# A decoder layer on eight cores: second tile of x sent for earlier, two weight pieces later, its root and scaling moved ahead

## The chip, the cores and the metric

The kernel runs on the 8 cores of one Trainium2 chip. Each core takes one prompt sequence of 2048 tokens and 16 decode rows; the cores exchange nothing. The metric is the device time in microseconds of the slowest core, as the median of several executions.

## The reference

One layer of a hybrid decoder, D = 1024, sequence 2048, batch 8. What matters is the start: the RMS norm of x and the first products with `w_in`.

```python
def _rmsnorm(x, g):
    xf = x.astype(jnp.float32)
    y = xf * lax.rsqrt(jnp.mean(xf * xf, axis=-1, keepdims=True) + EPS)
    return (y * g.astype(jnp.float32)).astype(x.dtype)

u = _rmsnorm(h, g_norm)
z = u @ w_in.astype(u.dtype)           # 1024 x 5120
a_val, a_glu, a_gate, b_x, b_gate = ...  # five slices of z, 1024 wide
v = a_val * jax.nn.sigmoid(a_glu)
v, new_a = _causal_dwconv(v, buf_a, w_dw_a, b_dw_a)      # width 31
v = jax.nn.silu(_layernorm(v, ln_g, ln_b)) * jax.nn.silu(a_gate)
xb, new_b = _causal_dwconv(b_x, buf_b, w_conv_b, b_conv_b)  # width 4
yb, h_last = _rglru(xb, h0, w_r, b_r, w_i, b_i, lam)
yb = yb * jax.nn.silu(b_gate)
h = h + jnp.concatenate([v, yb], axis=-1) @ w_out
h = h + (p @ w_pe) * jax.nn.sigmoid(h @ w_pg)
y = _rmsnorm(h, g_final)
```

## The kernel before

Channels lie on the 128 partitions, tokens along the free dimension, in four tiles of 512 tokens (NT = 4, TN = 512). x comes in as `xf[t]`, 8 blocks of 128x512 in float32, 2 MB a tile, sent for in two halves of four blocks; a row of a half is 8 KB. `w_in` is cut into 40 pieces of 128x1024; each is cast to bf16 on its way (512 KB read, 256 KB written) into a ring of 8 buffers. The order of the pieces is 0, 8, 1, 9, ...: a unit (c, nt), product of column block c of `a_val` and `a_glu` with token tile nt, needs pieces c and 8 + c. The first two loaded serve the units (0, nt), the third and fourth the units (1, nt).

All orders are written out by hand, one program for each engine, and semaphores tie them together.

- SP (`sp`, L1362 on) issues the constants, both halves of x0, the small `xs` and `blk32`, then waits for the first weight piece to land (L1368) and issues the six halves of x1, x2 and x3 (L1371) in a row. Its next wait belongs to the convolution, after 60 us.
- POOL (`pool`) waits for the first half of x0, issues pieces 0 and 1 (`cast`, L1182), clears two small buffers, issues pieces 2 and 3 and the identity (L1263). Then come its share of the sums of squares (`add_sq`, L1204 to L1208) for x1, the small matrices `diag_b(0)` (L1198), the same adds for x2, `cast(4)` and so on.
- ACT squares the blocks of a tile (`sq_x`, L659), takes the root (`root_x`, L666 and L668: Ln and Exp, with a first dummy Ln at L664 that brings the table in early) and the tanh of a unit (`tanh_glu`, L694).
- DVE adds squares (`add_sq`, L900), scales x to `uT` in bf16 (`uT_scale`, L894, eight blocks), and multiplies value and gate of a unit (`glu`, L929).
- PE sums squares over channels with a matrix of ones (`xstat(t)`: L403 waits for POOL's adds, L405 and L406 for DVE's), and makes the units with `a_pair` (L587 value, L589 gate, 16 products of 128x512, one after the other by block; the units (0, nt) wait for each block of `uT`). Its order is `xstat(0)`, `a_pair(0, 0)`, `xstat(1)`, `a_pair(1, 0)`, `a_pair(0, 1)`, `xstat(2)`, `a_pair(1, 1)`, `a_pair(0, 2)`, `xstat(3)`, `a_pair(1, 2)`, `a_pair(0, 3)`, `a_pair(1, 3)`. `a_pair` waits for both its pieces before it begins.
- PSUM banks are taken in turn from seven; a bank is taken again once its last reader is done (`bank_free`: a value product is done when `glu` has counted up `v_v`, a gate product when `tanh_glu` has counted up `a_th`). The value product of (0, 0) and the gate product of (0, 1) fall on the same bank.

Behind these units PE goes through 32 steps of convolutions, gates and recurrence, then the output projections.

Of the kernel before, what the change touches and what calls it, by code (L numbers as in the profile page):

```python
# [86 lines left out]
def build_nc():  # L87
# [171 lines left out]
    def vcol(i, c):  # L259
        return vecs_sb[:, i, c:c + 1]  # L260
# [4 lines left out]
    def bc(ap8):  # L265
        return ap8.unsqueeze(2).to_broadcast([128, 8, NS])
# [4 lines left out]
    def bcs(ap16):  # L271
        return ap16.unsqueeze(1).to_broadcast([128, 8, NS])

    def rq(ap):
        return ap.rearrange("p (r q) -> p r q", r=4)
# [29 lines left out]
    with ExitStack() as es:  # L305
# [3 lines left out]
        def sems(n, name):  # L309
            return [sem(f"{name}{i}") for i in range(n)]  # L310
# [3 lines left out]
        d_x0 = sems(2, "d_x0_")  # L314
        d_x = sems(8, "d_x")
# [25 lines left out]
        def slot_of(n):  # L341
            return ring[n % RING]

        def piece_in(n):
            return d_cast[n % RING], 16 * (n // RING + 1)
# [306 lines left out]
        def _(act):  # L652
            def sq_x(t):
                if t >= 2:
                    act.wait_ge(e_xs, t - 1)
                for kc in range(8):
                    if kc % 4 == 0:
                        act.wait_ge(d_x0[kc // 4] if t == 0 else d_x[2 * t + kc // 4], 16)
                    act.activation(out=xsq[t % 2][kc][:], in_=xf[t][:, kc, :], func=AF.Square).then_inc(a_sqx, 1)  # L659

            def root_x(t):
                ps = bank_of[("x", t)]
                if t >= 1:
                    act.activation(out=xsqs[:, 0, 0:1], in_=ones32[:, 0:1], func=AF.Ln)  # L664
                act.wait_ge(e_xs, t + 1)
                act.activation(out=ps[:], in_=ps[:], func=AF.Ln, scale=1.0 / D, bias=EPS).then_inc(a_lnx, 1)  # L666
                act.wait_ge(a_lnx, t + 1)
                act.activation(out=ps[:], in_=ps[:], func=AF.Exp, scale=-0.5).then_inc(a_rbx, 1)  # L668

            def root_xs():  # L670
                ps = bank_of[("xs",)]
                act.wait_ge(e_smp, E_S["xs"])
                act.activation(out=ps[:, 0:NS], in_=ps[:, 0:NS], func=AF.Ln, scale=1.0 / D, bias=EPS).then_inc(a_smp, 1)
                act.wait_ge(a_smp, A_S["lnx"])
                act.activation(out=rbs[:], in_=ps[:, 0:NS], func=AF.Exp, scale=-0.5).then_inc(a_smp, 1)
# [13 lines left out]
            def tanh_glu(c, nt):  # L689
                k = A_NO[(c, nt)]  # L690
                act.wait_ge(e_ag, k + 1)
                if k >= 2:
                    act.wait_ge(v_v, k - 1)
                act.activation(out=th[k % 2][:], in_=bank_of[("ag", c, nt)][:], func=AF.Tanh, scale=0.5).then_inc(a_th, 1)  # L694
# [88 lines left out]
            act.wait_ge(d_xs, 16)  # L783
            act.activation(out=xsqs[:], in_=xs[:], func=AF.Square).then_inc(a_smp, 1)
            root_x(0)
            sq_x(1)
            root_xs()
            tanh_glu(0, 0)
            root_x(1)
            sq_x(2)  # L790
            tanh_glu(1, 0)
            tanh_glu(0, 1)
            root_x(2)
            sq_x(3)
            tanh_glu(1, 1)
# [94 lines left out]
        def _(dve):  # L890
            def uT_scale(t, kcs):
                dve.wait_ge(a_rbx, t + 1)
                for kc in kcs:
                    dve.scalar_tensor_tensor(out=uT[:, kc, t * TN:(t + 1) * TN], in0=xf[t][:, kc, :], scalar=vcol(V_GN, kc),  # L894
                                             in1=bank_of[("x", t)][:], op0=ALU.mult, op1=ALU.mult).then_inc(v_uT, 1)

            def add_sq(t, j):
                q = xsq[t % 2]
                dve.wait_ge(a_sqx, 8 * t + j + 2)
                dve.tensor_tensor(out=q[j][:], in0=q[j][:], in1=q[j + 1][:], op=ALU.add).then_inc(v_xadd, 1)  # L900

            def uT_scale_s():
                dve.wait_ge(d_xs, 16)
                dve.tensor_tensor(out=uts[:], in0=xs[:], in1=bc(vecs_sb[:, V_GN, :]), op=ALU.mult).then_inc(v_smp, 1)
                dve.wait_ge(a_smp, A_S["rbx"])
                dve.wait_ge(v_smp, V_S["ut"])
                dve.tensor_tensor(out=uTs[:], in0=uts[:], in1=bcs(rbs[:]), op=ALU.mult).then_inc(v_smp, 1)
# [10 lines left out]
            def glu(c, nt):  # L918
                k = A_NO[(c, nt)]
                ps = bank_of[("av", c, nt)]  # L920
                dve.wait_ge(a_th, k + 1)
                dve.wait_ge(e_av, k + 1)
                if nt == 3:
                    dve.scalar_tensor_tensor(out=stA[:, c, :].rearrange("p (r q) -> p r q", r=4), in0=rq(th[k % 2][:])[:, :, 120:128],
                                             scalar=1.0, in1=rq(ps[:])[:, :, 120:128], op0=ALU.add, op1=ALU.mult).then_inc(v_stA, 1)
                if nt == 0 and c >= 2:
                    for g in range(4):
                        dve.wait_ge(d_vI[g], 16 * (c - 1))
                dve.scalar_tensor_tensor(out=vch[c % 2][:, :, nt * 128:(nt + 1) * 128], in0=rq(th[k % 2][:]), scalar=1.0, in1=rq(ps[:]),  # L929
                                         op0=ALU.add, op1=ALU.mult).then_inc(v_v, 1)  # L930
# [98 lines left out]
            add_sq(1, 4)  # L1029
            add_sq(1, 6)  # L1030
            uT_scale_s()
            glu(0, 0)
            uT_scale(1, range(8))
            add_sq(2, 4)
            add_sq(2, 6)
            glu(1, 0)
            glu(0, 1)
            uT_scale(2, range(8))
            add_sq(3, 4)
# [138 lines left out]
        def _(pool):  # L1178
            def cast(n):
                if n >= RING:  # L1180
                    pool.wait_ge(e_sz, DONE_NO[PIECES[n - RING]] + 1)
                pool.dma_start(out=slot_of(n)[:], in_=w_in[PIECES[n]]).then_inc(d_cast[n % RING], 16)  # L1182
# [75 lines left out]
            cast(1)  # L1258
            pool.memset(bxt[:, 0:3], 0.0).then_inc(p_zero, 1)
            pool.memset(vI[:, :, 0:8], 0.0).then_inc(p_zero, 1)  # L1260
            cast(2)
            cast(3)
            pool.dma_start(out=identb[:], in_=ident).then_inc(d_id, 16)  # L1263
# [76 lines left out]
        def _(sp):  # L1340
# [24 lines left out]
                             in_=xT_p[:, xcols(4 * k, 0, 4)].rearrange("p (k s) -> p k s", k=4)).then_inc(d_x0[k], 16)  # L1365
            sp.dma_start(out=flat(xs), in_=xT_s).then_inc(d_xs, 16)
            sp.dma_start(out=blk32[:], in_=blk).then_inc(d_blk, 16)
            sp.wait_ge(*piece_in(0))  # L1368
            for t in range(1, NT):
                for hf in range(2):  # L1370
                    sp.dma_start(out=xf[t][:, 4 * hf:4 * hf + 4, :],  # L1371
# [126 lines left out]
```

## Time and profile before

| | |
|---|---|
| median of 3 runs | 678.0 us (677.07 to 679.38) |
| profiled execution | 678.25 us |
| span of its slowest core (core 1) | 676.7 us |
| spans of all cores | 667.4 to 676.7 us |
| mean granted TensorE clock, core 1 | 0.974 |
| PE busy | 612.4 us (91%) |
| DVE, ACT, POOL busy | 427.2, 369.2, 175.0 us |
| PE in the chain that ended last | 72% of the span |
| x in that chain | 2% of the span |

The profiled execution is a single one, read on its slowest core; 1.55 us of it lie outside the span. PE is busy in nearly all 40 slices of the page but the first two and those around 440 to 520 us. An engine's idle time matters only where the chain passes through it. In the rows, L12 is line 12 of the kernel, SPq and PEq are the sequencers of SP and PE, q0 is the DMA queue filled by GpSimd (POOL) and q1 the one filled by SP. What x1 is in the text is `xf[1]`.

### The profile page before, as it was taken

The numbers are of one execution on the slowest core, as the hardware profiler recorded it, in microseconds if no ns is written. First come the engines' busy times: TensorE is split into PE (matmuls) and PEld (weight loads), VectorE is DVE, ScalarE is ACT, GpSimd is POOL, SyncE is SP. The second block draws the span as 40 slices with busy tenths as digits, with TensorE's granted clock in tenths as the row PEclk, the third lists the DMA queues.
The fourth block names the chain that finished last, engine by engine and source line by source line (L and its number), as shares of the span: only waits on it lengthen the run. The fifth ranks groups of instructions, "written<-read, shape, count | busy, mean of one in ns | idle before, by whom it ended". The sixth has DMA issues, their size and how long they took to land.

```text
span 676.7 us, 10883 instructions; the slowest of 8 cores (667.4 to 676.7 us)
## 1 busy us (share of the span) xinstructions
PE 612.4 (91%) x3186; PEld 277.5 (41%) x3186; DVE 427.2 (63%) x642; ACT 369.2 (55%) x592; POOL 175.0 (26%) x225
## 2 busy tenths in 40 slices
PE   3599899999999999999999577997999999999792
PEld 1134444444444444444444233442444444545340
DVE  1566367777767777777799755555356565655574
ACT  3584275657656576566788674771133343533352
POOL 1344114114141140311412297855400000000000
PEclk9899999999999999999999798998999999999996
DMA  8947532535436354352721558889931421740303
GB/s 170 293 132 113 102 57 49 98 59 91 66 49 98 60 72 82 53 99 34 124 45 24 87 86 155 147 135 238 248 115 17 130 89 17 188 151 1 112 18 128
DMA packets 41928, 68.17 MB, mean 101 GB/s; under 512 B 6960, under 2 KB 20656, under 8 KB 40832
## 3 DMA queue, kind: packets, MB, share of 16 engines
q0 software_dynamic: 19616, 28.88, 29.0%
q1 hardware_dynamic: 22256, 38.59, 19.5%
q8 instruction: 28, 0.46, 0.3%
q14 instruction: 28, 0.23, 0.1%
HBM read 79.15 MB, written 10.83 MB: 133 GB/s over the span
## 4 chain that ended last, share of the span: by engine, by line
PE 72%; DVE 9%; DMA 6%; issue 5%; ACT 4%; POOL 1%; SPq 1%; DVEq 1%; ACTq 0%; POOLq 0%
PE psg L420 26%; PE psg L454 8%; PE psg L515 6%; PE psg L505 6%; PE psg L503 6%; PE psg L481 5%; PE psg L444 3%; DMA cvb<-cvb 3%; DMA xf<-xT_p 2%; PE psg L587 2%; PE psg L589 2%; PE psg L519 2%; DVE hb L1011 1%; DVE xb L965 1%; DMA ring<-w_in 1%
## 5 line engine op out<-in xcount | busy, mean ns | idle before, releaser
L420 PE MATMUL psg<-uT,ring 128*128 128x512 bf16 x896 | 206.6, 381 | 0.0
L420 PEld LDWEIGHTS psg<-uT,ring 128*128 128x128 bf16 x896 | 86.8, 98 | 103.1 <-issue 2.4
L1214 POOL TENSOR_TENSOR asq<-aa 128x512 f32<-128x512 f32 x32 | 33.3, 1040 | 236.3 <-ACT aa L715 236.3
L481 PE MATMUL psg<-uT,ring 128*128 128x512 bf16 x256 | 59.4, 390 | 8.8 <-DVE cvb L982 8.8
L454 PE MATMUL psg<-vI,T 128*128 128x512 bf16 x288 | 66.8, 378 | 0.0
L505 PE MATMUL psg<-mixB,cvb 128*128 128x512 bf16 x256 | 62.8, 390 | 0.0
L988 DVE TENSOR_TENSOR hb<-psg,hb 128x512 f32<-128x512 f32 x32 | 22.0, 688 | 44.9 <-PE psg L503 44.9
L748 ACT ACTIVATE mixB<-hb 128x512 bf16<-128x512 f32 x24 | 15.1, 631 | 63.5 <-DVE hb L988 63.5
L694 ACT ACTIVATE th<-psg 128x512 f32<-128x512 f32 x32 | 19.1, 598 | 54.6 <-PE psg L420 48.4
L982 DVE TENSOR_TENSOR cvb<-psg,cvb 128x512 bf16<-128x512 f32 x32 | 21.6, 685 | 35.9 <-DMA cvb<-cvb 35.8
L1220 POOL TENSOR_TENSOR cv<-cv,accQ 128x512 f32<-128x512 f32 x32 | 39.9, 1271 | 13.9 <-DVE cv L975 13.8
L481 PEld LDWEIGHTS psg<-uT,ring 128*128 128x128 bf16 x256 | 24.8, 100 | 39.7 <-issue 13.4
L454 PEld LDWEIGHTS psg<-vI,T 128*128 128x128 bf16 x288 | 27.5, 97 | 32.9
L505 PEld LDWEIGHTS psg<-mixB,cvb 128*128 128x128 bf16 x256 | 25.4, 101 | 31.6 <-issue 4.8
L971 DVE SCALAR_TENSOR_TENSOR mixB<-xb,thg 128x512 bf16<-128x512 f32 x32 | 35.3, 1104 | 4.5 <-DVE xb L965 4.5
L503 PE MATMUL psg<-cvb,wox 128*128 128x512 bf16 x128 | 33.2, 381 | 4.8 <-DVE cvb L982 4.8
L755 ACT ACTIVATE thp<-psg 128x512 f32<-128x512 f32 x32 | 19.1, 598 | 29.4 <-PE psg L515 29.4
L701 ACT ACTIVATE cv<-psg,cst_sb 128x512 f32<-128x512 f32 x32 | 22.0, 688 | 23.7 <-PE psg L454 23.5
L965 DVE TENSOR_TENSOR_SCAN xb<-aa,xb,xb 128x512 f32<-128x512 f32 x24 | 30.8, 1284 | 6.2 <-DVE xb L960 6.2
L911 DVE TENSOR_SCALAR xb<-psg,cst_sb 128x512 f32<-128x512 f32 x32 | 23.9, 748 | 15.4 <-PE psg L444 15.4
L444 PE MATMUL psg<-bxt,diagB 128*128 128x512 bf16 x128 | 32.9, 379 | 0.0
L503 PE MATMUL psg<-cvb 128*128 128x512 bf16 x128 | 32.8, 379 | 0.0
(212 smaller groups left out, 1066.7 us busy)
## 6 DMA issues: line engine op xcount, KB each, us to landing
ring<-w_in POOLq DMA_DIRECT2D x40, 256.0 KB, 7.7
T<-taps POOLq DMA_DIRECT2D x32, 288.0 KB, 5.8
xf<-xT_p SPq DMA_DIRECT2D x8, 1024.0 KB, 12.6
hb<-xT_p SPq DMA_DIRECT2D x32, 256.0 KB, 7.6
yT_p<-hb SPq DMA_DIRECT2D x32, 256.0 KB, 2.2
vI<-vch SPq DMA_DIRECT2D x32, 128.0 KB, 2.6
cvb<-cvb SPq DMA_DIRECT2D x32, 128.0 KB, 4.7
cvb<-w_out POOLq DMA_DIRECT2D x12, 256.0 KB, 5.9
```

What stands on the lines that cost most here:

```text
L420: i = pe.matmul(ps[:], lhsT=w[:, kc * 128:(kc + 1) * 128], rhs=uT[:, kc, nt * TN:(nt + 1) * TN], start=(kc == 0), stop=(kc == 7))
L444: i = pe.matmul(ps[:], lhsT=diagB[c % 2][:, k, :], rhs=bxt[:, nt * TN + k:nt * TN + k + TN], start=(k == 0), stop=(k == KB - 1))
L454: i = pe.matmul(ps[:], lhsT=T[i_ % NT_T][:, dq, :], rhs=vI[:, g, dq:dq + TN], start=(dq == 0), stop=(dq == 8))
L481: i = pe.matmul(ps[:], lhsT=slot_of(p)[:, kc * 128:(kc + 1) * 128], rhs=uT[:, kc, nt * TN:(nt + 1) * TN], start=(kc == 0), stop=(kc == 7))
L503: i = pe.matmul(rq(ps[:]), lhsT=wo(kc, m), rhs=vT(kc, s), start=(k == 0), stop=(k == 15))
L505: i = pe.matmul(ps[:], lhsT=wo(kc, m), rhs=mixB[:, kc - 8, s * TN:(s + 1) * TN], start=(k == 0), stop=(k == 15))
L515: i = pe.matmul(ps[:], lhsT=wpg(kc, m), rhs=h16(s, kc), start=(kc == 0), stop=(kc == 7))
L911: dve.tensor_scalar(out=xb[u % 4][:], in0=bank_of[("cb", u)][:], scalar1=vcol(V_BCB, u // 4), scalar2=None, op0=ALU.add).then_inc(v_xb, 1)
L965: dve.tensor_tensor_scan(out=h[:], data0=aa[u % 2][:], data1=h[:], initial=xb[(u - 1) % 4][:, TN - 1:TN] if nt > 0 else 0.0, op0=ALU.mult, ...
L971: dve.scalar_tensor_tensor(out=rq(mixB[:, c, nt * TN:(nt + 1) * TN]), in0=nat(h[:]), scalar=0.5, in1=rq(thg[u % 2][:]), op0=ALU.mult, op1= ...
L1214: pool.tensor_tensor(out=a2[u % 2][:], in0=aa[u % 2][:], in1=aa[u % 2][:], op=ALU.mult).then_inc(p_a2, 1)
L1220: pool.tensor_tensor(out=cv[:, n, :], in0=cv[:, n, :], in1=rstd[:], op=ALU.mult).then_inc(p_mul, 1)
```

## The change

SP waits for the second half of x0 instead of the first weight piece before it sends for x1 to x3. POOL waits for the first half of x1 (`d_x[2]`) before it issues pieces 2 and 3. On ACT `root_x(1)` goes ahead of `tanh_glu(0, 0)` and loses its dummy Ln, and `tanh_glu(1, 0)` goes ahead of `sq_x(2)`. On DVE the scaling of x1 goes ahead of `glu(0, 0)`, and `glu(1, 0)` ahead of the adds for x2. PE keeps its order.

```diff
--- before.py
+++ after.py
@@ -660,7 +660,7 @@
 
             def root_x(t):
                 ps = bank_of[("x", t)]
-                if t >= 1:
+                if t >= 2:
                     act.activation(out=xsqs[:, 0, 0:1], in_=ones32[:, 0:1], func=AF.Ln)
                 act.wait_ge(e_xs, t + 1)
                 act.activation(out=ps[:], in_=ps[:], func=AF.Ln, scale=1.0 / D, bias=EPS).then_inc(a_lnx, 1)
@@ -785,10 +785,10 @@
             root_x(0)
             sq_x(1)
             root_xs()
+            root_x(1)
             tanh_glu(0, 0)
-            root_x(1)
+            tanh_glu(1, 0)
             sq_x(2)
-            tanh_glu(1, 0)
             tanh_glu(0, 1)
             root_x(2)
             sq_x(3)
@@ -1029,11 +1029,11 @@
             add_sq(1, 4)
             add_sq(1, 6)
             uT_scale_s()
+            uT_scale(1, range(8))
             glu(0, 0)
-            uT_scale(1, range(8))
+            glu(1, 0)
             add_sq(2, 4)
             add_sq(2, 6)
-            glu(1, 0)
             glu(0, 1)
             uT_scale(2, range(8))
             add_sq(3, 4)
@@ -1258,6 +1258,7 @@
             cast(1)
             pool.memset(bxt[:, 0:3], 0.0).then_inc(p_zero, 1)
             pool.memset(vI[:, :, 0:8], 0.0).then_inc(p_zero, 1)
+            pool.wait_ge(d_x[2], 16)
             cast(2)
             cast(3)
             pool.dma_start(out=identb[:], in_=ident).then_inc(d_id, 16)
@@ -1365,7 +1366,7 @@
                              in_=xT_p[:, xcols(4 * k, 0, 4)].rearrange("p (k s) -> p k s", k=4)).then_inc(d_x0[k], 16)
             sp.dma_start(out=flat(xs), in_=xT_s).then_inc(d_xs, 16)
             sp.dma_start(out=blk32[:], in_=blk).then_inc(d_blk, 16)
-            sp.wait_ge(*piece_in(0))
+            sp.wait_ge(d_x0[1], 16)
             for t in range(1, NT):
                 for hf in range(2):
                     sp.dma_start(out=xf[t][:, 4 * hf:4 * hf + 4, :],
```

ACT, from the root of the decode rows (L673) to the tanh of unit (0, 1). `xsq_0_97<-xf_95` is the first square of x2, `psg<-psg 128x512` the root, `th_71` and `th_72` the two tanh buffers.

```order
 L673 ACTIVATE psg<-psg 128x16
 L675 ACTIVATE rbs<-psg 128x16
-L694 ACTIVATE th_71<-psg 128x512
-L664 ACTIVATE xsqs<-ones_83 128x1
 L666 ACTIVATE psg<-psg 128x512
 L668 ACTIVATE psg<-psg 128x512
+L694 ACTIVATE th_71<-psg 128x512
+L694 ACTIVATE th_72<-psg 128x512
 L659 ACTIVATE xsq_0_97<-xf_95 128x512
...
 L659 ACTIVATE xsq_7_104<-xf_95 128x512
-L694 ACTIVATE th_72<-psg 128x512
 L694 ACTIVATE th_71<-psg 128x512
```

The tanh of unit (1, 0) now stands between the root of x1 and the squares of x2.

DVE, from the decode rows to the second glu of buffer `vch_73`. `uT<-xf_94` is the scaling of x1, `vch_73<-th_71` and `vch_74<-th_72` are the glu of the units (0, 0) and (1, 0), L900 the adds for x2.

```order
 L907 TENSOR_TENSOR uTs<-uts,rbs 128x128
-L929 SCALAR_TENSOR_TENSOR vch_73<-th_71,psg 128x4x128
 L894 SCALAR_TENSOR_TENSOR uT<-xf_94,cst_sb,psg 128x512 x8
+L929 SCALAR_TENSOR_TENSOR vch_73<-th_71,psg 128x4x128
+L929 SCALAR_TENSOR_TENSOR vch_74<-th_72,psg 128x4x128
 L900 TENSOR_TENSOR xsq_4_101<-xsq_4_101,xsq_5_102 128x512
 L900 TENSOR_TENSOR xsq_6_103<-xsq_6_103,xsq_7_104 128x512
-L929 SCALAR_TENSOR_TENSOR vch_74<-th_72,psg 128x4x128
 L929 SCALAR_TENSOR_TENSOR vch_73<-th_71,psg 128x4x128
```

Both glu stand between the scaling of x1 and the adds for x2.

## Rows read from the trace of the kernel before

**Rows 1.** the cores: us from first to last instruction, mean granted TensorE clock

```profile
core 1: 676.7 us, clock 0.974
```

**Rows 2.** chain that ended last, 0 to 110 us: start, us, what

```profile
16.74 8.45 DMA xf<-xT_p
...
30.60 1.95 PE psg L403 x2
...
35.52 0.22 PE psg L589
...
42.87 0.86 PE psg L403 x2
...
44.58 0.86 PE psg L406 x2
```

**Rows 3.** waits by line, two windows: total, times, longest, in us

```profile
SPq L1368 <- DMA ring<-w_in: 12.6, 1, 12.6
...
PE psg L403 <- POOL xsq L1208: 5.1, 1, 5.1
```

**Rows 4.** ACT in order of time: start, us, what [idle before <-releaser]

```profile
13.36 2.19 ACT L659 ACTIVATE xsq<-xf 128x512 f32<-128x512 f32 x4 [1.58 <-DMA xf<-xT_p]
...
28.40 2.19 ACT L659 ACTIVATE xsq<-xf 128x512 f32<-128x512 f32 x4 [0.94 <-DMA xf<-xT_p]
...
36.57 4.26 ACT L659 ACTIVATE xsq<-xf 128x512 f32<-128x512 f32 x8
...
43.02 0.60 ACT L694 ACTIVATE th<-psg 128x512 f32<-128x512 f32 x1 [0.28 <-PE psg L589]
```

**Rows 5.** DMA queues in 14 to 16, then 18 to 20: packets, MB, share

```profile
q0 software_dynamic: 141, 0.26, 103.2%
...
q0 software_dynamic: 186, 0.33, 104.7%
```

**Rows 6.** POOL in order of time

```profile
11.41 1.07 POOL L1182 DMA_DIRECT2D ring<-w_in  x2
...
12.44 0.56 POOL L1263 DMA_DIRECT2D identb<-ident  x1
...
26.57 1.26 POOL L1204 TENSOR_TENSOR xsq<-xsq,xsq 128x512 f32<-128x512 f32 x1 [13.57 <-ACT xsq L659]
...
40.51 1.27 POOL L1208 TENSOR_TENSOR xsq<-xsq,xsq 128x512 f32<-128x512 f32 x1
```

**Rows 7.** DVE in order of time

```profile
29.66 2.80 DVE L900 TENSOR_TENSOR xsq<-xsq,xsq 128x512 f32<-128x512 f32 x2 [5.25 <-ACT xsq L659]
...
33.03 0.69 DVE L929 SCALAR_TENSOR_TENSOR vch<-th,psg 128x512 bf16<-128x512 f32 x1
...
36.77 5.36 DVE L894 SCALAR_TENSOR_TENSOR uT<-xf,cst_sb,psg 128x512 bf16<-128x512 f32 x8 [3.06 <-ACT psg L668]
```

**Rows 8.** DMA issues from 41, then 471.7: count, KB, us to landing

```profile
ring<-w_in POOLq DMA_DIRECT2D x1, 256.0 KB, 3.6
...
wr_sb<-w_r POOLq DMA_DIRECT2D x1, 256.0 KB, 11.7
```

**Rows 9.** DMA queues in 471.2 to 474.9, then 480.5 to 483.5

```profile
q1 hardware_dynamic: 386, 0.60, 74.4%
...
q0 software_dynamic: 2, 0.00, 0.6%
...
q1 hardware_dynamic: 79, 0.61, 66.6%
...
q0 software_dynamic: 81, 0.13, 29.2%
```

**Rows 10.** all transfers of tile xf in the first 75 us

```profile
DMA to landing us min/median/max: 8.0/12.6/20.9
```

**Rows 11.** stages: length, busy us by engine, PEclk, DMA share, GB/s

```profile
30.90:34.20 3.30, 3.25 (x4) 0.91 (x4) 2.71 (x5) 3.24 (x5) 1.01 (x1) 0.51 1.01 343
...
34.30:37.60 3.30, 3.30 (x15) 1.43 (x14) 0.83 (x2) 2.17 (x5) 0.00 (x0) 1.00 0.99 365
```

## The prediction

> **What bounds the kernel now.** I read the cores first: the slowest is core 1 with a span of 676.7 us at a mean granted clock of 0.974 [rows 1]; its execution took 678.25 us, 1.55 us more than the span, and the median of the runs shown is 678.0. All arithmetic below is on core 1 of that execution. The page gives PE 91% of the span, and the only long stretch near the change in which PE does not work is at the start. So the chain of waits of the first 50 us decides. It reads: weight piece 0, then the second tile of x (x1) sent for at 16.74 and its first half landed 8.45 later, at 25.2; then squares, the adds on POOL and DVE, the sum over channels on PE (L403 to L406) ending at 35.31, and the products of unit (1, 0) behind it; the same sum for tile x2 runs from 42.87 to 44.58 + 0.86 = 45.44 [rows 2]. I call that last time S2. From it on tiles 2 and 3 repeat one pattern and PE has no gap that belongs to the start, so I take a shift of S2 to be carried to the end, one for one. PE stood still for 5.1 us ahead of L403, for the adds on POOL [rows 3]. The change is worth whatever it does to S2.
>
> **Part 1, x1 goes out earlier.** SP stood 12.6 us at piece 0 [rows 3] and issued at 16.74. It now waits for the second half of x0, which ACT could square from 13.36 [rows 4], so the issue moves about 3.3 us forward. The landing moves by something else. In 14 to 16 us the GpSimd queue (q0) moved 0.26 MB in 2 us, the size of one weight piece, with the 16 DMA engines full; in 18 to 20, when x1 had long been issued, the engines were still full with q0 and the answer has no row of x's queue at all [rows 5]. So x1 stood behind four pieces of 2.0 us each. Now it stands behind two: 4.0 us earlier, first half at 21.3, second at 24.4 (28.40 before [rows 4]).
>
> **Part 2, the sum of x1.** POOL issues pieces 2 and 3 and the identity behind its new wait, 11.41 to 13.00 before, 1.6 us [rows 6], and its adds for x1 are queued behind those three issues. So the adds begin at 22.9 instead of one square-pair after the landing (26.57 [rows 6]), and hand over 26.57 to 30.60 = 4.0 us later [rows 2, 6], at 26.9. The DVE adds ended at 29.66 + 2.80 = 32.46 [rows 7], 1.9 us after the last square (28.40 + 2.19); now 24.4 + 2.2 + 1.9 = 28.5. L405 and L406 ended 35.31 - 32.46 = 2.9 us behind them at a mixed clock; I take 1.8 at the full one. The sum of x1 ends at 30.3, 5.0 us earlier. ACT's root goes directly behind the squares instead of behind a table load, a tanh and a table load, which costs nothing and hides nothing here, since before, too, ACT waited for PE. DVE's scaling of x1, 36.77 before and thus 1.46 behind the sum [rows 7], begins at 31.8 and ends 5.36 later at 37.1.
>
> **Part 3, pieces 2 and 3.** This is where the 5 us can go. Unit (1, 0), the first products after the sum, needs both pieces. They went out at 11.4 and lay there long before 35. Now they go out at 21.3 and 21.9, when five halves of x (5 MB) are already in SP's queue. With the engines to themselves a piece took 3.6 us to land [rows 8]; two would be there by about 27.5. Beside a full SP queue the nearest row is the second of the transfers that POOL issued from 471.16 on: 11.7 us to landing [rows 8], issued 0.6 behind the first as piece 3 is. That gives 21.9 + 11.7 = 33.6. From the counts: in 480.5 to 483.5 the two queues shared the engines packet for packet, 81 of q0 against 79 of SP's queue, whose packets were then about 7.7 KB (0.61 MB), close to the 8 KB rows of x [rows 9]. That is 3 us x 16 engines / 80 = 0.6 us for one pair on one engine. A piece is 128 rows, 8 per engine; two pieces are 16 pairs, 9.6 us. With the 1.6 us that a lone piece needs beyond its 2.0 of data: 21.3 + 1.6 + 9.6 = 32.5, plus what is already in flight ahead. That head is not nothing: from 471.2 to 474.9 SP's queue sent 386 packets and q0 two, though POOL had issued at 471.16 [rows 9], so 3.7 us passed instead of about 1.4, which puts the landing at 34.8. I take 34.5 for piece 3. The bounds are 27.5 (free engines) and, if all of x goes first, the last half of x before (issued at about 19.3, longest landing 20.9 [rows 10], so 40.2), less 4.0, plus two pieces of 2.0 and 0.4: 40.6.
>
> The Trainium skill ("DMA: Bandwidth & Descriptors", section "Queues, rings and completion order") says that each DMA engine takes turns between queues by whole packets, typically 9 to 17 descriptors at a time. By it the eight rows of a piece would pass together, and what that gives is the second rival. The counts of [rows 9], 81 against 79, fit single rows in turn better.
>
> **Part 4, what hangs on unit (1, 0).** Two things were cut loose before and are chained now.
> First, PE. Idle from 30.3 to 34.5, it starts cold: after the 5.1 us gap before, the granted clock was 0.51 of full, the 1.2 GHz level, for the next 3.3 us, then 1.00 [rows 11]. The 16 products step by 0.22 us [rows 2], 3.45 us in all at 2.4 GHz, 6.9 at 1.2; with 3.3 us at half, 5.2. They end at 39.7.
> Second, ACT. The squares of x2 used to stand ahead of the tanh of unit (1, 0) and ran at 36.57, right behind the root [rows 4]. In the new order they stand behind that tanh, and it waits for unit (1, 0). In before the tanh took 0.28 + 0.60 after PE [rows 4]: squares from 40.6. POOL's adds for x2 ended at 40.51 + 1.27 = 41.78, 5.2 us after the squares began [rows 4, 6]; now 45.8. PE has finished unit (0, 1) at 39.7 + 3.45 = 43.2 and waits for them. The sum of x2 takes 45.44 - 42.87 = 2.6, so S2 = 48.4 against 45.44: **3.0 us later**. In short, S2 = landing of piece 3 + 13.9, and the point from which the change loses is a landing after 31.5.
> Third, DVE. The first glu goes behind the scaling of x1. It frees the PSUM bank that the second product of unit (0, 1) takes (seven banks in turn; freed by v_v). It ran at 33.03 before [rows 7]; now not before 37.1 + 0.7 = 37.8. With the pieces late this is hidden, as PE comes there at 39.7. With the pieces early it is the floor: unit (0, 1) cannot start before 37.8 and can no longer follow DVE channel by channel.
>
> Sum: -5.0 at the sum of x1, +4.2 waiting for piece 3, +1.7 half clock, +2.1 for squares that start after the tanh instead of beside PE's work: +3.0. Dropping one root's table warm-up and table load (1.5 us of ACT) is hidden. Profiled execution 678.25 + 3.0 = 681.25; on the median, 678.0 + 3.0 = **681.0 us**.
>
> **Rivals.**
> (a) The pieces get through at once, since SP's queue yields. For it: a transfer from POOL that finds the engines free lands in 3.6 us. Against: two q0 packets in 3.7 us behind a busy SP queue. Then piece 3 lands by 27.5, unit (1, 0) starts warm at 30.3, ends 33.8, squares of x2 from 34.7, adds done at 39.9; PE stands until 37.8 for the bank, ends unit (0, 1) at 41.2 and S2 is 43.8, 1.7 earlier: 676.3 us. If the gap makes PE cold again, 1.7 of that is lost: 678. Some other core may gain a little more. This is the mechanism that ends on the other side; it decides at a landing before 31.5.
> (b) The pieces pass in groups of rows: each waits at most for eight rows of x (3.1 us, the distance of the two landings 25.2 and 28.4) and then takes 2.0: 21.3 + 1.6 + 2 x 3.1 + 2 x 2.0 = 33.1 at most and 30.0 with half the waits. S2 then is between 1.7 earlier and 1.6 later, middle 678.0.
> (c) The pieces stand behind all of x, first come first served, as x1 stood behind the pieces before. For it: [rows 5], and 386 packets against 2. Against: the even counts later. Landing 40.6, S2 9.1 later: 687 us; 684 if only part of the queue is ahead.
> (d) The change doesn't do what it says: x1's first half lands no earlier, since it now shares with pieces 0 and 1, which then come late for the first products. The new wait then puts pieces 2 and 3 behind 25 us: 685 us.
>
> **How the numbers follow.** Forecast, landing between 33 and 37: 0.50, 681.0, its own range 679.5 to 683.5, to 685 if the sum of x2 starts cold as well (2.6 us at half clock). (a) 0.17, (b) 0.15, (c) 0.13, (d) 0.05. A measurement of this kernel tells about 0.3%, 2 us, from no change. Faster by more: half of (a) and a rest of (b), 0.10. Within: the rest of (a), most of (b), and 0.05 of the forecast, 0.27. Slower: 0.63. The range 675.5 to 686.0 leaves out the best end of (a), the worst of (c) and part of (d), about 0.15.
>
> **What would show it.** Right: x1's first squares at about 21.3; an idle PE ahead of the first product of unit (1, 0), put down to a weight piece; the squares of x2 directly behind the second tanh, near 40; L403 of x2 waiting for POOL. Wrong: piece 3 landed before 31.5, then the wait moves to unit (0, 1) and names DVE; or squares of x1 still at 25.

## The result and the profile after

The changed kernel took 685.97 us (684.24 to 687.26, 4 runs) beside 677.54 us (676.54 to 679.38, 4 runs): ratio 1.0117, 95% interval 1.0094 to 1.0139, 8.4 us slower where the forecast was 3.0. Two later series on other chips gave 1.0083 [1.0048, 1.0118] and 1.0089 [1.0054, 1.0125], some 5.6 to 6.0 us. Raw medians below can contain executions in which groups of cores were granted a lower clock late in the kernel, which the kernel before shows too; the ratios leave those out, but for that of e9, all of whose executions had such cores, and where too few others were left no ratio is given.

The profiled execution is read on its slowest core, now core 7. All figures of the prediction were on core 1, the slowest before [rows 1], so both are shown.

```profile
core 1: 674.2 us, clock 0.972
...
core 7: 684.0 us, clock 0.964
```

The chain that ended last, core 7 (start, us, what), answers to [rows 2]:

```profile
12.70 7.76 DMA xf<-xT_p
20.50 0.49 issue
20.99 0.52 POOL ring L1182
21.51 14.54 DMA ring<-w_in
36.19 0.58 PE psg L587
...
43.54 0.63 ACT xsq L659
44.30 0.94 POOL xsq L1204
...
48.61 2.05 PE psg L403 x2
50.66 1.48 PE psg L405 x2
52.14 0.86 PE psg L406 x2
```

This is the predicted chain in the predicted order: first half of x1, then a weight piece, then unit (1, 0), the squares of x2, POOL's adds, the sum. It no longer passes through the sum of x1, which is done early. S2 is 52.14 + 0.86 = 53.00 here; L403 takes 2.05 us of it, where [rows 2] has 0.86 (a product in float32 stands in the rows twice, so `x2` is one product). The means over the cores below are taken from each core's rows in order of time, which puts S2 some 0.15 us lower than this chain does: 52.8 on this core.

The waits of the same core from 19 to 56 us (total, times, longest) answer to [rows 3]:

```profile
POOL diagB L1198 <- DMA identb<-ident: 12.9, 1, 12.9
...
POOL ring L1182 <- DMA xf<-xT_p: 9.9, 1, 9.9
ACT th L694 <- PE psg L589: 9.5, 1, 9.5
...
PE psg L587 <- DMA ring<-w_in: 6.4, 1, 6.4
...
PE psg L403 <- POOL xsq L1208: 3.7, 2, 2.7
```

PE waits 6.4 us for the weight piece. ACT waits 9.5 us for PE with the tanh of unit (1, 0), and the squares of x2, whose data has landed by then (in e1, below, they start at 29.7 to 31.4), are queued behind it. The 5.1 us that PE stood ahead of L403 in [rows 3] have become one wait of 1.0 (sum of x1) and one of 2.7 (sum of x2).

The engines in order of time, core 7: first POOL, then ACT, then DVE, then PE (start, us, what, idle before and its releaser); they answer to [rows 4, 6, 7].

```profile
20.99 1.05 POOL L1182 DMA_DIRECT2D ring<-w_in  x2 [9.92 <-DMA xf<-xT_p]
22.03 0.54 POOL L1264 DMA_DIRECT2D identb<-ident  x1
22.58 1.29 POOL L1204 TENSOR_TENSOR xsq<-xsq,xsq 128x512 f32<-128x512 f32 x1
...
44.30 1.27 POOL L1204 TENSOR_TENSOR xsq<-xsq,xsq 128x512 f32<-128x512 f32 x1 [3.84 <-ACT xsq L659]
...
20.55 2.19 ACT L659 ACTIVATE xsq<-xf 128x512 f32<-128x512 f32 x4 [1.73 <-DMA xf<-xT_p]
...
42.53 0.60 ACT L694 ACTIVATE th<-psg 128x512 f32<-128x512 f32 x1 [9.52 <-PE psg L589]
43.02 4.26 ACT L659 ACTIVATE xsq<-xf 128x512 f32<-128x512 f32 x8
...
31.20 5.36 DVE L894 SCALAR_TENSOR_TENSOR uT<-xf,cst_sb,psg 128x512 bf16<-128x512 f32 x8 [2.96 <-ACT psg L668]
...
28.73 1.02 PE L406 MATMUL psg<-xsq,ones 128*128 128x512 f32 x2
...
36.19 0.58 PE L587 MATMUL psg<-uT,ring 128*128 128x512 bf16 x1 [6.44 <-DMA ring<-w_in]
...
48.61 2.05 PE L403 MATMUL psg<-xsq,ones 128*128 128x512 f32 x2 [2.73 <-POOL xsq L1208]
```

The squares of x1 start at 20.55 and the sum of x1 ends at about 29.6, two steps of 0.43 behind 28.73. The adds for x1 follow the three DMA issues on POOL as computed. One wait is new and not in the prediction: the identity, issued behind the two pieces, lands later still, and `diag_b(0)` (L1198), which stands on POOL ahead of the adds for x2, waits 12.9 us for it and runs from 39.43 to 40.47. It does not bind here, as POOL then waits another 3.84 us for the squares.

The issues of 21.0 to 24.5 (count, KB, us to landing), and the queues of core 7 in 21.0 to 24.5, in 28 to 32 and in 32 to 36 (packets, MB, share) answer to [rows 8, 9]:

```profile
ring<-w_in POOLq DMA_DIRECT2D x2, 256.0 KB, 12.6
...
q1 hardware_dynamic: 150, 1.09, 97.0%
...
q1 hardware_dynamic: 120, 0.87, 73.6%
q0 software_dynamic: 120, 0.21, 30.0%
...
q1 hardware_dynamic: 134, 0.98, 73.2%
q0 software_dynamic: 131, 0.19, 27.2%
```

The first row of a piece passes at 25.47, 4.5 us after POOL's issue at 20.99; then the queues share by count, 120 to 120 and 134 to 131, one row of 8 KB for one row of a piece. In the answer on the issues 12.6 is the median of the two pieces: the first took 10.6 us to land, the second 14.5, as in the chain above.

The stages of core 7 (length, busy us of PE, PEld, DVE, ACT and POOL with counts, granted clock, DMA share, GB/s) answer to [rows 11]:

```profile
36.00:39.00 3.00, 2.81 (x7) 1.02 (x8) 1.15 (x2) 0.00 (x0) 0.00 (x0) 0.50 0.77 279
39.00:42.00 3.00, 3.00 (x9) 1.08 (x8) 0.00 (x0) 0.00 (x0) 1.04 (x1) 0.58 0.01 3
...
46.00:48.60 2.60, 0.00 (x0) 0.02 (x1) 2.23 (x2) 2.58 (x5) 2.46 (x3) 0.95 0.00 0
48.60:53.00 4.40, 4.39 (x7) 1.88 (x8) 1.02 (x2) 0.66 (x2) 1.46 (x3) 0.64 0.52 80
```

Unit (1, 0) runs at 1.2 GHz for 5.3 us behind the 6.4 us gap, and the sum of x2 mostly at 1.2 GHz behind a 2.7 us gap. That second half-speed stretch is not on every core.

The same milestones from each core's rows (us; mean, and lowest to highest, of the eight cores):

| | before | after | forecast |
|---|---|---|---|
| first squares of x1 | 24.4 | 20.1 | 21.3 |
| sum of x1 ends | 34.9 | 29.5 | 30.3 |
| unit (1, 0) starts | right behind | 35.8 (34.8 to 38.4) | 34.5 |
| squares of x2 start | 36.3 | 42.3 | 40.6 |
| L403 of x2 starts | 42.5 | 47.9 | 45.8 |
| S2 | 45.1 (42.8 to 46.4) | 51.6 (49.2 to 55.2) | 48.4 |
| mean of the spans | 672.1 | 679.0 | |

S2 moved by 6.5 in the mean and by 8.8 at its latest; the mean span moved by 6.9 and the slowest by 7.3. What lies behind S2 stayed: 627.0 us in the mean before, 627.4 after.

### The profile page after: what moved, and what is told of

Its sections match the earlier page's. It is cut to its first block, busy times and chain, and to the rows that moved or that the text cites. A ratio compares the mean times of both kernels' runs of the same rounds, so it can differ in the third digit from the quotient of the medians.

```text
span 684.0 us, 10881 instructions; the slowest of 8 cores (673.8 to 684.0 us)
## 1 busy us (share of the span) xinstructions
PE 618.8 (90%) x3186; PEld 279.5 (41%) x3186; DVE 428.1 (63%) x642; ACT 365.7 (53%) x589; POOL 174.9 (26%) x225
## 4 chain that ended last, share of the span: by engine, by line
PE 71%; DVE 9%; DMA 7%; issue 6%; ACT 4%; POOL 1%; SPq 1%; DVEq 1%; ACTq 0%; POOLq 0%
PE psg L420 25%; PE psg L454 8%; PE psg L505 6%; PE psg L515 6%; PE psg L503 6%; PE psg L481 5%; PE psg L444 3%; DMA xf<-xT_p 3%; DMA cvb<-cvb 3%; DMA ring<-w_in 2%; PE psg L587 2%; PE psg L589 2%; PE psg L519 2%; DVE hb L1011 1%; DVE xb L965 1%
## 5 line engine op out<-in xcount | busy, mean ns | idle before, releaser
L420 PE MATMUL psg<-uT,ring 128*128 128x512 bf16 x896 | 206.6, 381 | 0.0
L481 PE MATMUL psg<-uT,ring 128*128 128x512 bf16 x256 | 59.5, 390 | 6.0 <-DVE cvb L982 6.0
L505 PE MATMUL psg<-mixB,cvb 128*128 128x512 bf16 x256 | 64.9, 399 | 0.0
L587 PE MATMUL psg<-uT,ring 128*128 128x512 bf16 x64 | 26.8, 419 | 9.3 <-DMA ring<-w_in 6.4
L701 ACT ACTIVATE cv<-psg,cst_sb 128x512 f32<-128x512 f32 x32 | 21.9, 686 | 23.1 <-PE psg L454 23.0
```

The lines of the kernel that those rows point to most:

```text
L420: i = pe.matmul(ps[:], lhsT=w[:, kc * 128:(kc + 1) * 128], rhs=uT[:, kc, nt * TN:(nt + 1) * TN], start=(kc == 0), stop=(kc == 7))
L481: i = pe.matmul(ps[:], lhsT=slot_of(p)[:, kc * 128:(kc + 1) * 128], rhs=uT[:, kc, nt * TN:(nt + 1) * TN], start=(kc == 0), stop=(kc == 7))
L505: i = pe.matmul(ps[:], lhsT=wo(kc, m), rhs=mixB[:, kc - 8, s * TN:(s + 1) * TN], start=(k == 0), stop=(k == 15))
L587: iv = pe.matmul(ps_v[:], lhsT=slot_of(nv)[:, kc * 128:(kc + 1) * 128], rhs=uT[:, kc, nt * TN:(nt + 1) * TN], start=(kc == 0), stop=(kc == 7))
```

## The experiments

Theory T (the prediction's, with its sizes mended): the loss is made of the late pieces, which share the engines with five halves of x, and of the order, which hangs the squares of x2 behind unit (1, 0). Rivals: the order alone is the whole loss (O); the pieces alone are (W); or the half clock behind the gaps is what the forecast lacked (C). "S2" is again the mean over the cores of the profiled execution; before it was 45.1. All diffs are against the changed kernel.

**Waits alone** (e1): the order of ACT and DVE put back, the waits of SP and POOL kept.

```diff
-                if t >= 2:
+                if t >= 1:
...
-            root_x(1)
             tanh_glu(0, 0)
-            tanh_glu(1, 0)
+            root_x(1)
             sq_x(2)
+            tanh_glu(1, 0)
...
-            uT_scale(1, range(8))
             glu(0, 0)
-            glu(1, 0)
+            uT_scale(1, range(8))
             add_sq(2, 4)
             add_sq(2, 6)
+            glu(1, 0)
```

> SP's and POOL's new waits, with the order of ACT and DVE of before. Theory (pieces 2 and 3 stand beside SP's full queue, and the squares of x2 are chained to them by the new order): piece 3 still lands at 35 to 38 and PE still starts cold, but the squares of x2 are done by then. S2 (end of the sum over x2 on PE) is the landing plus about 9.5 for the units (1, 0) and (0, 1) plus 2.6, near 48, against 45.1 as the mean of the cores before and 51.6 after: 3 to 4 us slower than before. Rival (the new order of root and glu is the whole loss): no slower than before. Rival (the late pieces are the whole loss, whatever the order): 8 us slower.

Measured 683.08 us, ratio 1.0049 [1.0031, 1.0067], 3.3 us slower. S2 47.3. Unit (1, 0) starts at 35.8 in the mean and waits 6.0 to 6.9 us for the piece, as in the changed kernel, but the squares of x2 start at 29.7 to 31.4 and nowhere is there a gap of more than 0.1 us ahead of L403 of x2. So the late pieces alone cost 2.2 us of S2. The late identity is close behind: POOL's adds for x2 begin only at 39.2 to 40.5, behind `diag_b(0)`, and end 0.1 to 1.7 us before L403, on core 3 so late (43.98, L403 at 44.12) that they hold it up by 0.1; in e6 the least distance is 0.3.

**Order alone** (e2): SP's and POOL's waits as before, the new order kept.

```diff
-            pool.wait_ge(d_x[2], 16)
...
-            sp.wait_ge(d_x0[1], 16)
+            sp.wait_ge(*piece_in(0))
```

> ACT's and DVE's new order, with SP's and POOL's waits of before. Theory: the pieces lie ready, the sum over x1 ends near 35 as before; the scaling of x1 then ends at 41.7, the first glu 0.7 later frees the bank, unit (0, 1) cannot start before 42.4 and S2 comes 3.45 + 2.6 later, near 48.5: about 3 us slower than before, PE waiting for DVE glu ahead of unit (0, 1). Rival (late pieces are the whole loss): same as before. Rival (the order is the whole loss): 8 us slower.

Ratio 1.0104 [1.0085, 1.0124], 7 us slower, from three executions; S2 50.3. That is more than the 3 us of the theory and near the whole loss, as O has it. Core 3 of its profile, in order of time, and its stages:

```profile
37.56 5.36 DVE L894 SCALAR_TENSOR_TENSOR uT<-xf,cst_sb,psg 128x512 bf16<-128x512 f32 x8 [4.55 <-ACT psg L668]
...
42.84 1.28 DVE L929 SCALAR_TENSOR_TENSOR vch<-th,psg 128x512 bf16<-128x512 f32 x2
...
43.77 0.59 PE L587 MATMUL psg<-uT,ring 128*128 128x512 bf16 x1 [4.21 <-DVE vch L929]
...
39.40:43.40 4.00, 0.16 (x1) 0.00 (x0) 4.00 (x7) 3.74 (x8) 1.97 (x2) 0.90 0.01 2
43.40:46.80 3.40, 3.03 (x8) 1.10 (x9) 1.92 (x4) 1.00 (x2) 3.26 (x3) 0.50 0.01 2
```

With the pieces on time the third chain of part 4 shows: unit (0, 1) cannot start until the first glu, behind the whole scaling of x1, has freed the bank. PE stands 4.2 us and is then at 1.2 GHz. The order therefore costs much whichever way the pieces come.

**No wait on POOL** (e3): the changed kernel less one line.

```diff
-            pool.wait_ge(d_x[2], 16)
```

> The changed kernel without POOL's wait, so that pieces 2 and 3 go out at 11.4 again and x1 at 12.7. Theory (a queue that comes later stands behind what the other has issued): x1's first half lands near 25 as before, four pieces being ahead, so it comes out as the order alone does, about 3 us slower than before. Rival (the two queues share from the start): x1's first half lands 1 to 2 us earlier, the pieces later but before 30, and the loss is 1 to 2 us.

Ratio 1.0086 [1.0057, 1.0115], 5.8 us slower; S2 50.2, squares of x1 at 21.9 to 25.1, 23.5 in the mean against 24.4 before. Sent for early on SP but with the four pieces ahead of it again, x1 is only 0.9 us earlier than before, and what is left is the order: as e2. The mechanism was foreseen and its price was twice as large, as in e2 with half speed behind the wait for the bank.

**The rest of x held back** (e4): SP waits for x1 to land before it sends for x2 and x3. Pieces 2 and 3 then share with one half of x instead of five.

```diff
             for t in range(1, NT):
+                if t == 2:
+                    sp.wait_ge(d_x[3], 16)
```

> The changed kernel, with SP sending for x2 and x3 only once the second half of x1 has landed. Only the queue beside pieces 2 and 3 is taken away. Theory: piece 3 lands by 28 to 29, before the sum over x1 ends (near 29.5); what is left is the bank: unit (0, 1) from 37.5 on, S2 at 43.5 to 45.5: between 1.5 us faster and the same as before, 7 us faster than the changed kernel. Rival (the pieces are late because POOL issues them late, not for the queue): piece 3 still after 33, 6 to 8 us slower than before.

Ratio 1.0004 [0.9992, 1.0016], no change; S2 45.3. The issues of 18 to 24 us, core 7:

```profile
ring<-w_in POOLq DMA_DIRECT2D x2, 256.0 KB, 5.2
```

The pieces land in 5.2 us as their median instead of 12.6 (4.8 and 5.5 instead of 10.6 and 14.5), the first row of a piece passes 1.2 us after its issue instead of 4.5, and unit (1, 0) starts right behind the sum of x1, at 27.6 to 30.4. The halves of x queued ahead of and beside the pieces are the cause of their lateness. What the new order costs is still in it: PE waits for the bank, here on core 7.

```profile
PE psg L587 <- DVE vch L929: 4.2, 1, 4.2
```

**The rest of x held back, old order** (e5): e4 and e1's order together.

> SP's and POOL's waits of the change, SP holding x2 and x3 until the second half of x1 has landed, ACT's and DVE's order of before. Theory: pieces by 28 to 29; the sum over x1 ends near 29.5; DVE scales x1 from 31 to 36.5 with the bank already free, so that unit (0, 1) follows DVE block by block and ends at 37.2; squares of x2 (landed by about 34) done by then; S2 near 40, 5 us before the 45.1 of before: 4 to 5 us faster than before. Rival (S2 is bounded by something else in the start, as the run with x2 held came out level): the same as before.

675.04 us (673.67 to 675.58), ratio 0.9936 [0.991, 0.9963], 4.4 us faster than before. S2 40.5, 4.6 earlier. Both of the changed kernel's aims (x1 earlier, pieces behind it) pay once the pieces are not in a full queue and the order is left alone. Core 7, waits from 19 to 46 us: none for a piece or for the bank is left, and what stays is x itself and its squares.

```profile
POOL xsq L1204 <- ACT xsq L659: 9.5, 2, 4.9
...
ACT xsq L659 <- DMA xf<-xT_p: 4.2, 3, 2.5
...
PE psg L403 <- POOL xsq L1208: 2.2, 1, 2.2
```

**Squares put back** (e6): only the squares and adds of x2 go ahead of the tanh and glu of unit (1, 0); root and scaling of x1 stay early.

```diff
             tanh_glu(0, 0)
-            tanh_glu(1, 0)
             sq_x(2)
+            tanh_glu(1, 0)
...
             glu(0, 0)
-            glu(1, 0)
             add_sq(2, 4)
             add_sq(2, 6)
+            glu(1, 0)
```

> The changed kernel with the squares of x2 ahead of the tanh of unit (1, 0) again, and the adds for x2 ahead of its glu; root and scaling stay where the change has them. Theory: piece 3 still at 35 to 36, PE at half clock behind it, but the sum over x2 runs right behind unit (0, 1): S2 near 48, 3 us slower than before instead of 8. Rival (late pieces alone make the loss, the order of the squares hides beside them): 8 us slower as the changed kernel.

682.49 us, ratio 1.0048 [1.0023, 1.0073], 3.3 us slower; S2 48.0. In time equal to the waits alone within the intervals; S2 is 0.7 later than there, as is unit (1, 0) (36.4 against 35.8). So with late pieces the whole price of the order, 3.3 us of S2 (the mean of the three profiles of the changed kernel is 51.3) and 2 to 5 of time, is the second chain of part 4, the squares behind the tanh; the bank is hidden, as part 4 said.

**The clock** (e7 to e12): idle products of ones, whose result nobody reads, hold PE busy in the gaps: 18 ahead of unit (1, 0) and 8 ahead of the sum of x2 in e7, e9 and e11, only 9 ahead of the sum in e12. They are extra work on PE. The changed kernel ran beside them in e8 and e10.

```diff
+            def keep_busy(n):
+                for _ in range(n):
+                    pe.matmul(psM[:, 0:128], lhsT=ones32[:], rhs=ones32[:], start=True, stop=True)
...
             xstat(1)
+            keep_busy(18)
             a_pair(1, 0)
             a_pair(0, 1)
+            keep_busy(8)
             xstat(2)
```

> The changed kernel with 18 idle products of ones (128x128, into a bank that is cleared later) on PE ahead of unit (1, 0) and 8 ahead of the sum over x2, in time in which PE waits anyway. Theory (half clock behind each gap adds 2 to 3 us to the two units and 2 us to the sum): 3 to 4.5 us of the 8 come back, clock 1.00 from 36 to 53. Rival (the clock costs nothing, since the squares or the pieces are late anyway): the time of the changed kernel, 8 us slower than before.

> The changed kernel once more, as the partner of the next run on the same chip: 7 to 9 us slower than before, S2 near 51.6 as the mean of the cores.

> The kernel with idle products once more, beside the changed one. Its S2 came 2.5 us earlier in the mean (49.1 against 51.6), at clock 1.00 all through, but its time could not be told from the changed kernel's on another chip. Theory (half clock costs what S2 shows): 2 to 3 us less than the changed kernel. Rival (what the start gains is lost behind S2, since PE is asked for more or the start is no longer what bounds): no difference to the changed kernel, with S2 early.

> The changed kernel once more, for a comparison on one chip with the next two. Ratio 1.008 to 1.012, S2 50.5 to 51.6 in the mean of the cores, the sum of x2 at half clock on about half of the cores.

> The changed kernel with 18 idle products of ones ahead of unit (1, 0) and 8 ahead of the sum of x2, on the same chip. If the clock at the start has a price in time, S2 comes about 2 us earlier and the time follows by 1.5 to 2.5 us. If S2's clock part is made up for later, S2 is 2 us earlier and the time is within 1 us. If idle products draw the granted clock down later, as the 0.79 on four cores in the earlier run, the time is 15 us or more above the changed kernel again.

> Only 9 idle products, ahead of the sum of x2, none ahead of unit (1, 0). The 16 products of unit (1, 0) stay at the mixed clock (about 5.3 us for its half-clock part on core 7); the sum of x2 takes 2.6 us on all cores instead of 4.3 on five of eight. If the half clock of the sum is the term that the prediction lacked, S2 comes 1.0 to 1.5 us earlier in the mean and the time 1 to 2 us below the changed kernel. If it is made up for later, the time is the same.

| run | time, us | ratio | S2, mean | S2, latest |
|---|---|---|---|---|
| e7 idle products | 685.94 | 1.0098 [1.0063, 1.0132] | 49.0 | 50.1 |
| e8 changed | 684.87 | 1.0083 [1.0048, 1.0118] | 50.7 | 53.3 |
| e9 idle products | 703.24 | 1.0413 [1.0357, 1.0469] | 48.5 | 49.1 |
| e10 changed | 686.76 | 1.0089 [1.0054, 1.0125] | 51.5 | 53.7 |
| e11 idle products | 702.91 | none | 49.9 | 51.8 |
| e12 sum only | 705.69 | none | 50.5 | 51.5 |

For S2 the answer is clear. In e7 the granted clock of core 7 was 1.00 from 29.8 to 53. In e12 the sum of x2, at half speed on four cores of e10, ran at full speed on all eight. Core 7, PE in order of time, e12 (18 rows for the 9 idle products):

```profile
45.26 2.17 PE L599 MATMUL psm<-ones 128*128 128x128 f32 x18
48.16 1.10 PE L403 MATMUL psg<-xsq,ones 128*128 128x512 f32 x2 [0.73 <-POOL xsq L1213]
49.10 1.02 PE L405 MATMUL psg<-xsq,ones 128*128 128x512 f32 x2
```

S2 came 1.1 earlier in the mean with the sum alone (e12 against e10), and 1.6 and 2.1 with both (e11 against e10, e9 against e8). For the time the answer stays open. e9's 703 is no price of the start: cores 2 to 5 had spans of 697 to 702, the others 673 to 681, and what sets them apart lies 400 us later, where they ran at a lower clock. Core 3, stages, e8 and then e9:

```profile
400.00:460.00 60.00, 52.55 (x299) 24.11 (x298) 34.05 (x54) 41.90 (x71) 46.62 (x47) 1.00 0.91 156
```

```profile
400.00:460.00 60.00, 54.83 (x249) 22.98 (x248) 32.51 (x52) 38.62 (x65) 45.14 (x46) 0.79 0.89 134
```

Executions of the kernel before showed groups of cores at a mean clock near 0.93 and below too, so the idle products are not its only cause. In the two series of e8 to e12, 11 of 24 executions of the kernel before had cores at a mean clock below 0.95, 6 of 15 of the changed kernel, and 21 of 22 with idle products; in e7, on another chip, it was none of 6. So the idle products seem to make it more frequent, but by what, and why not in e7, stays open. Among the cores that were not so slowed, over all executions, the mean span in e11 was 679.1 against 679.3 in e10, and in e9 677.7 against 678.5 in e8, each with an error of about 0.5. So the 1.6 to 2.1 us of S2 did not visibly reach the end. Rival C holds for S2 and is not shown for the time. The gains in time that e7, e11 and e12 were expected to show were missed or could not be told.

## Why the prediction was off

Direction and chain came out, the size did not: +3.0 foreseen, +8.4 measured, and 5.6 and 6.0 in the repeats. The measured median lies just inside the range. What failed is the sum S2 = landing of piece 3 + 13.9, in the landing and in the terms behind it, and that it was worked out on one core. Of the marks that were to show it, the wait for a weight piece ahead of unit (1, 0), the squares of x2 behind the second tanh and L403 of x2 waiting for POOL are all in the rows above; the squares came at 42.3 and not near 40.

- **Part 1** held. Squares of x1 21.3 foreseen, 20.1 measured (mean of the cores): 4.3 us earlier than before, for two pieces of 2.0 us fewer ahead of it.
- **Part 2** held. The sum of x1 moved from 34.9 to 29.5, 5.4 against the forecast of 5.0.
In size the forecast was 1.3 us short: 34.5 against 35.8 in the mean, 34.8 to 38.4 by core. The row of 11.7 us that it leaned on was too short a stand-in for piece 3, which took 14.5 on core 7. Experiment e4 ties the lateness to the halves of x behind x1.
- **Part 4, second chain** held: ACT waited 9.5 us with the tanh, the squares followed it. e6 prices it at 3.3 us of S2 (51.3 against 48.0).
- **Part 4, third chain** held as a floor hidden by the late pieces. Alone it is dearer than the expectation of e2 had it: 7 us against 3, where the gap of 4.2 us also brings half speed. e4, with the pieces on time and x2 held back, came to 1.0004, about 678.3, and its unit (0, 1) began at half speed (0.43 us from product to product on core 7): of rival (a)'s two values 678 fits and 676.3 does not.
- **The terms that failed** are the clock's and the chain's behind the landing, "S2 = landing of piece 3 + 13.9". Measured in the mean: 6.5 from the first product to the squares against 6.1 (unit (1, 0) ran 4.7 us at half speed in the mean, 3.5 to 5.6 by core, where 3.3 was taken from [rows 11]); 5.6 from the squares to L403 against 5.2 (POOL's adds on core 7 start at 44.30, 45.53 and 46.94, and the last is 1.53 long against 1.27 in [rows 6]; PE starts 0.14 behind it); 3.6 for the sum of x2 against 2.6, since on five of eight cores it took 4.1 to 4.3 mostly at half speed behind the 2.7 us gap. Together 15.7 instead of 13.9. The prediction had this last case only as the edge of a range, not in its sum.
- In S2: forecast 48.4, measured 51.6: 1.3 is the landing and 1.9 these terms. As a shift it is 6.5 against 3.0, since the base, too, differs by 0.3: core 1 stood at 45.4 in its chain and the mean at 45.1, half of it the way of counting.
- **One core for eight** was the second fault. On core 1, which the whole sum was about, S2 went in the chain from 45.44 to 49.38, 3.9 later against 3.0. On core 7 it went from 44.80 to 53.00. The time is that of the slowest core, and the latest S2 moved by 8.8; in the repeats the latest S2 moved by 6.9 and 7.3 and the time by 5.6 and 6.0, so that this is why the first comparison gave 8.4 is not shown. One core does not follow its own S2 either: the span of core 1 fell from 676.7 to 674.2 though its S2 came 3.9 later.
- That a shift of S2 is carried to the end holds within about 2 us across the kernels, whose S2 is each taken from one profile: mean S2 and ratio moved by +6.5 and +8.4 (changed, in the repeats +5.6 and +5.6, +6.4 and +6.0), +2.2 and +3.3 (e1), +5.2 and +7.0 (e2), +5.1 and +5.8 (e3), +2.9 and +3.3 (e6), +0.2 and +0.3 (e4), -4.6 and -4.4 (e5). For the shift that only the idle products brought it was not seen: in e7 S2 moved by +3.9 and the time by +6.6.

## What to carry to other kernels

A wait that moves a small transfer behind a big one also moves it, and what is issued behind it, into whatever the big queue holds by then: count the rows ahead of it and beside it, and hold back the bulk (here four halves of x, which nobody needed yet) rather than the piece. Before putting an operation that depends on PE ahead of one that does not on an in-order engine, ask what happens when PE is late, since the new order is only as good as the wait ahead of it. And compute a start-up chain on all cores, with the half-speed case of each new gap as a line of the sum.

## What the runs showed that was not expected

- A gap of 2.73 us on PE ahead of the sum of x2, the same on all cores of three profiles to 0.01 us, was followed by half speed on 5, 3 and 4 of the 8 cores and by full speed on the others. The two groups differ in what went before: on the 12 cores with the half speed, unit (1, 0) had run its first 4.6 to 5.9 us at half speed, on the 12 others its first 2.8 to 4.3. Why the two go together, no run shows.
- Granted clocks between the two levels for whole stretches, 0.79 in 400 to 460 us of e9, on some cores and in the kernel before as well (a mean clock below 0.95 on two to six cores in 14 of its 66 executions).
- Two queues of very unequal rows (8 KB, and 2 KB or less) share by count, not by bytes: two pieces of 0.26 MB each, 2 us of the engines for each [rows 5], took 10.6 and 14.5 us to land beside x, and 4.8 and 5.5 with only one half of x beside them.
